# Up and gate projections of a feed-forward block, chunks 1 to 10, as seven quarter products instead of eight, with the block order up c, down c-1, gate c

## The chip, the core and the metric

The program runs on one core of one Trainium2 chip. The metric is the device time of one execution in microseconds (us).

## What is computed

Two stacked models run over one sequence of 512 tokens with 1024 features. The first is two layers of attention. The second is two layers, each with a feed-forward block, a recurrent mixer, a cross-attention over 256 memory rows and a second feed-forward block. The change is in the four feed-forward blocks:

```python
def rmsnorm(x, g):
    xf = x.astype(jnp.float32)
    y = xf * lax.rsqrt(jnp.mean(xf * xf, axis=-1, keepdims=True) + EPS)
    return (y * g.astype(jnp.float32)).astype(x.dtype)

def swiglu(h, w1, w3, w2):
    return (jax.nn.silu(h @ w1) * (h @ w3)) @ w2
...
        x = x + 0.5 * swiglu(rmsnorm(x, ffn1_norm[l]), ffn1_w1[l], ffn1_w3[l], ffn1_w2[l])
```

D_FF is 2816, that is 11 chunks of 256 hidden features. All data is float32.

## The kernel before

**Layout.** The residual `XT` lies transposed in SBUF: features on partitions, eight tiles of 128 features (`KD` = 8) by 512 tokens. Each product of two float32 matrices is made of three matmuls in the fp32r type: both operands are split into a high half (a rounded copy, written by ScalarE) and a low half (the rest, written by VectorE), and `split_products` (L254) issues high x high, high x low and low x high into the same sum. A matmul takes a stationary operand of 128 x 128 and streams 512 columns past it.

**Weights.** They come in 242 blocks of 128 x 2048 (1 MB), in the order of use. SP loads block g once the low half of block g-2 is done (`load_upto`, L208), since there are two raw buffers. ScalarE writes the high half once block g-2 has been used by TensorE (`split_hi`, L215), VectorE the low half (`split_lo`, L225). Semaphores `w_hi_done`, `w_lo_done` and `w_used` count these.

**Feed-forward.** `FeedForward` (L1463) runs four times, a stage each. A chunk c has an up block and a gate block (each: 2 tiles of hidden features x 8 tiles of inputs x 3 = 48 matmuls of 512 columns, `features_block`, L276) and a down block (8 output tiles x 2 x 3 = 48 matmuls). TensorE runs up 0, gate 0, then for c from 1 to 10: up c, gate c, down c-1, and then down 10. Up writes PSUM banks 0 and 1, gate banks 2 and 3, down banks 4 to 7, two output tiles (a pair) at a time, so pair 2 writes the banks of pair 0 and pair 3 those of pair 1.

**Beside it.** VectorE multiplies the up result by the row `R` of reciprocal norms (L1544), ScalarE applies silu (L1499), VectorE multiplies by `R` again (`weigh`, L1548) and by the gate result (L1553). ScalarE and VectorE split the product h into halves (L1503, L1557), and VectorE adds half of each pair of down results to `XT` (`add`, L1566). TensorE waits in `down` for the addition of two pairs earlier. At the start of a stage `rows.sums` and `rows.turn` are short groups of TensorE matmuls put between those of gate 0: they turn the sums of squares into `R`, with small operations of VectorE (`mean`, `refine`) and ScalarE (`root`, `row`) in between. GpSimd does nothing in these stages.

The order on each engine is that of the calls in `scalar`, `vector` and `tensor`: nothing reorders it.

## Time and profile before

| | |
|---|---|
| runs | 2985.59, 2987.79, 2988.18 us, median 2987.79 |
| profiled execution | span 2985.6 us, its time among the runs 2985.59 us |
| granted TensorE clock, mean | 0.998 |
| busy | PE 2956.7 us, weight loads 2426.5, DVE 1661.0, ACT 1134.2, POOL 71.8 |
| matmuls | 14146, each with a weight load of its own |
| chain that ended last | PE 87%, DVE 6%, ACT 5% |
| DMA queues | 25.5% of the 16 engines' span |
| weight blocks | 241 transfers of 1 MB, 4.8 us from issue to landing |

PE is TensorE, PEld its weight loads, DVE VectorE, ACT ScalarE, POOL GpSimd, SP the queue that issues transfers. A matmul's row in the timeline has its start and its own length, and lengths overlap, since matmuls are pipelined: the pace is read from one start to the next. A row that stands for several instructions sums their lengths. The four feed-forward stages take up about half of the span, from 734 to 1100, 1488 to 1852, 1852 to 2218 and 2605 to 2970 us.

### The profile page before, as it was taken

How to read it: one execution, taken by the hardware profiler on the slowest of the kernel's cores; microseconds unless marked ns; L12 is line 12 of the kernel's file. 1: busy time of each engine (PE TensorE's matmuls, PEld its weight loads, DVE VectorE, ACT ScalarE, POOL GpSimd, SP SyncE). 2: the span in 40 equal slices, each digit the busy share in tenths (PEclk: the TensorE clock that was granted, in tenths of full speed). 3: DMA queues.
4: the chain of work that ended last, by engine and by line, in shares of the span. 5: the costliest groups of instructions: out<-in, count | busy, mean ns of one | idle time of the engine just before them, and what ended most of it. 6: DMA issues, size and time to landing. Idle time of an engine off the chain costs nothing.

```text
span 2985.6 us, 33257 instructions
## 1 busy us (share of the span) xinstructions
PE 2956.7 (99%) x14146; PEld 2426.5 (81%) x14146; DVE 1661.0 (56%) x1901; ACT 1134.2 (38%) x1357; POOL 71.8 (2%) x84
## 2 busy tenths in 40 slices
PE   9999999999999999999999999999999999999998
PEld 7786877878888888888888888888888888888887
DVE  5656555566554564665645446545564665645455
ACT  5536446454222236434522223222236434422222
POOL 0000000000000000200000000000000300000000
PEclk9999999999999999999999999999999999999999
DMA  4121221212323232113222222222232023222221
GB/s 158 43 93 56 86 96 36 94 64 86 110 95 121 99 106 101 41 71 140 73 99 99 92 91 99 99 92 99 99 111 105 32 71 141 72 98 99 99 95 61
DMA packets 41923, 270.52 MB, mean 91 GB/s; under 512 B 5776, under 2 KB 6032, under 8 KB 10544
## 3 DMA queue, kind: packets, MB, share of 16 engines
q1 hardware_dynamic: 41776, 268.40, 25.5%
q8 instruction: 112, 1.84, 0.2%
q14 instruction: 35, 0.29, 0.0%
HBM read 266.22 MB, written 2.10 MB: 90 GB/s over the span
## 4 chain that ended last, share of the span: by engine, by line
PE 87%; DVE 6%; ACT 5%; issue 1%; DVEq 0%; POOL 0%; DMA 0%; ACTq 0%; SPq 0%; POOLq 0%
PE PS L257 26%; PE PS L259 26%; PE PS L258 26%; DVE w_lo L231 3%; ACT w_hi L223 3%; DVE XT L1566 2%; PE PS L2187 1%; PE PS L635 1%; PE PS L1155 1%; PE PS L1183 1%; PE PS L694 0%; PE PS L996 0%; PE PS L2167 0%; PE PS L2168 0%; ACT SP L741 0%
## 5 line engine op out<-in xcount | busy, mean ns | idle before, releaser
L223 ACT ACTIVATE w_hi<-w_raw 128x2048 fp32r<-128x2048 f32 x241 | 461.2, 1914 | 1125.6 <-PE PS L259 1125.4
L231 DVE TENSOR_TENSOR w_lo<-w_raw,w_hi 128x2048 fp32r<-128x2048 f32 x239 | 547.7, 2292 | 383.0 <-ACT w_hi L223 382.0
L257 PE MATMUL PS<-uh_b,w_hi 128*128 128x512 f32 x1312 | 511.7, 390 | 0.0
L259 PE MATMUL PS<-uh_b,w_lo 128*128 128x512 f32 x1312 | 510.6, 389 | 0.0
L258 PE MATMUL PS<-ul_b,w_hi 128*128 128x512 f32 x1312 | 510.5, 389 | 0.0
L257 PE MATMUL PS<-uh_a,w_hi 128*128 128x512 f32 x864 | 339.6, 393 | 1.1 <-DVE ul_a L583 0.7
L258 PE MATMUL PS<-ul_a,w_hi 128*128 128x512 f32 x864 | 336.4, 389 | 0.0
L259 PE MATMUL PS<-uh_a,w_lo 128*128 128x512 f32 x864 | 336.4, 389 | 0.0
L259 PEld LDWEIGHTS PS<-uh_b,w_lo 128*128 128x128 f32 x1312 | 246.3, 188 | 51.4
L258 PEld LDWEIGHTS PS<-ul_b,w_hi 128*128 128x128 f32 x1312 | 246.3, 188 | 50.8
L257 PEld LDWEIGHTS PS<-uh_b,w_hi 128*128 128x128 f32 x1312 | 246.3, 188 | 50.7
L257 PE MATMUL PS<-ff_h_hi,w_hi 128*128 128x512 f32 x704 | 278.9, 396 | 3.8
L258 PE MATMUL PS<-ff_h_lo,w_hi 128*128 128x512 f32 x704 | 274.3, 390 | 0.0
L259 PE MATMUL PS<-ff_h_hi,w_lo 128*128 128x512 f32 x704 | 274.0, 389 | 0.0
L1566 DVE SCALAR_TENSOR_TENSOR XT<-PS,XT 128x1024 f32<-128x1024 f32 x175 | 214.0, 1223 | 86.6 <-PE PS L259 85.7
L257 PE MATMUL PS<-w_hi,uh_a 128*128 128x512 f32 x640 | 252.7, 395 | 7.2 <-DVE ul_a L317 7.1
L258 PE MATMUL PS<-w_lo,uh_a 128*128 128x512 f32 x640 | 250.2, 391 | 0.0
L259 PE MATMUL PS<-w_hi,ul_a 128*128 128x512 f32 x640 | 250.0, 391 | 0.0
L1544 DVE TENSOR_TENSOR ff_a<-PS,R 128x1024 f32<-128x1024 f32 x44 | 53.9, 1225 | 253.2 <-PE PS L259 248.4
L257 PEld LDWEIGHTS PS<-uh_a,w_hi 128*128 128x128 f32 x864 | 162.3, 188 | 35.4 <-DVE ul_a L583 1.1
L259 PEld LDWEIGHTS PS<-uh_a,w_lo 128*128 128x128 f32 x864 | 162.2, 188 | 34.0
L258 PEld LDWEIGHTS PS<-ul_a,w_hi 128*128 128x128 f32 x864 | 162.3, 188 | 32.6
(346 smaller groups left out, 3770.1 us busy)
## 6 DMA issues: line engine op xcount, KB each, us to landing
w_raw<-in_weights SPq DMA_DIRECT2D x241, 1024.0 KB, 4.8
XT<-in_xT SPq DMA_DIRECT2D x8, 256.0 KB, 6.3
mem_raw<-in_mem SPq DMA_DIRECT2D x2, 1024.0 KB, 4.9
out<-XT SPq DMA_DIRECT2D x8, 256.0 KB, 2.0
bands<-in_bands SPq DMA_DIRECT2D x2, 768.0 KB, 6.4
mask_numbers<-in_masks SPq DMA_DIRECT2D x1, 1152.0 KB, 7.3
w_raw<-in_weights SPq DMA_DIRECT2D x4, 256.0 KB, 5.5
p_raw<-in_pT SPq DMA_DIRECT2D x2, 512.0 KB, 3.3
```

The source lines that it names most:

```text
L223: act.activation(self.hi[g % 2][:], self.raw[g % 2][:], ACT.Copy).then_inc(self.hi_done.sem, 1)
L231: dve.tensor_tensor(self.lo[g % 2][:], self.raw[g % 2][:], self.hi[g % 2][:], ALU.subtract).then_inc(self.lo_done.sem, 1)
L257: pe.matmul(out, sh, mh, start=first, stop=False)
L258: pe.matmul(out, sh, ml, start=False, stop=False)
L259: return pe.matmul(out, sl, mh, start=False, stop=last)
L635: i = pe.matmul(self.at[t], self.m.QT[0:HEAD + 2, h, t * P:(t + 1) * P], self.m.KT[0:HEAD + 2, h, 0:(t + 1) * P], start=True, stop=True)
L1155: i = pe.matmul(self.k.PS[odd * HEAD:(odd + 1) * HEAD, 7, j * P:SEQ], m.V[:, j, h * HEAD:(h + 1) * HEAD], m.PT[h % self.BUFFERS][:, PTOFF[ ...
L1183: i = pe.transpose(flat[:, a:a + P], self.S(h)[:, SOFF[t] + j * P:SOFF[t] + (j + 1) * P], self.k.ident)
L1544: dve.tensor_tensor(m.a[:], k.PS[:, 0:2, :], R, ALU.mult).then_inc(self.scaled.sem, 1)
L1566: i = dve.scalar_tensor_tensor(x, k.PS[:, b:b + 2, :], 0.5, x, ALU.mult, ALU.add)
L2187: i = pe.matmul(k.PS[:, b, a:a + 64], tile, right(tile, n), start=True, stop=True)
```

## The change

Weights of up and gate for chunks 1 to 10 lie in another order in their block: as four quarters a12, a11, a22 and a21 of 128 x 512 (half of the inputs by 128 of the 256 hidden features). GpSimd forms s3 = a11 + a21, s1 = a22 + a21 (over a21), s2 = s1 + a11 and s4 = s2 + a12 (`sums`), with three of them in one buffer `S`. ScalarE and VectorE split first the 1536 columns of a12, a11 and a22 (`hi_first`, `lo_first`), and, when the sums are there, the 1536 columns of `S` and the last 512 of the raw block (`hi_rest`, `lo_rest`). The activations have four combinations `T` as well, formed once in each stage from `xg`, the residual times the gain: two on GpSimd, two on VectorE, each 128 x 1024, each split into halves.

A block is then seven products of quarters, each 4 x 3 = 12 matmuls of 256 columns, into columns 0 to 255 of banks 0 to 3 (`paired`). Three of the seven are added by the hardware onto what a bank holds: a12 onto bank 0, a22 onto bank 2, s4 onto bank 3. In between ScalarE copies bank 0 once (`first_copy`) and VectorE reads the banks six times, 256 columns each (`first_sums`, `first_quarter`, `last_sums`), and so puts together the four quarters of the result in `m.a` (up) or `m.h` (gate). Up 0 and gate 0 stay as they were; gate 0 writes banks 4 and 5, and its `rows.sums` stands after the first group instead of the fourth.

The order of blocks is up c, down c-1, gate c, and the queues of ScalarE and VectorE are rewritten for it. Masks of a later stage come as bytes, without a conversion on VectorE, and some buffers lie elsewhere. Semaphores of the attention stages are used again under joined names.

```diff
+    def sums(self, pool, g, free):
+        raw = self.raw[g % 2]
+        a12, a11, a22, a21 = (raw[:, j * 512:(j + 1) * 512] for j in range(4))
+        s3, s2, s4 = (self.S[:, j * 512:(j + 1) * 512] for j in range(3))
+        pool.wait_ge(*self.loaded[g % 2].at(16 * (g // 2 + g % 2)))
+        pool.wait_ge(*free)
+        pool.tensor_tensor(s3, a11, a21, ALU.add)
+        pool.drain()
+        pool.tensor_tensor(a21, a22, a21, ALU.add)
+        pool.drain()
+        pool.tensor_tensor(s2, a21, a11, ALU.add)
+        pool.drain()
+        pool.tensor_tensor(s4, s2, a12, ALU.add).then_inc(self.summed.sem, 1)
+    def hi_first(self, act, g):
+        assert g == self.hi_next, g
+        self.hi_next += 1
+        act.wait_ge(*self.loaded[g % 2].at(16 * (g // 2 + g % 2)))
+        act.wait_ge(*self.used.at(g - 1))
+        act.activation(self.hi[g % 2][:, 0:1536], self.raw[g % 2][:, 0:1536], ACT.Copy).then_inc(self.hi_first_done.sem, 1)
+    def hi_rest(self, act, g):
+        act.wait_ge(*self.summed.at(self.paired[g] + 1))
+        act.activation(self.hi2[g % 2][:], self.S[:], ACT.Copy)
+        act.activation(self.hi[g % 2][:, 1536:], self.raw[g % 2][:, 1536:], ACT.Copy).then_inc(self.hi_done.sem, 1)
...
+    def lo_rest(self, dve, g):
+        dve.wait_ge(*self.hi_done.at(g + 1))
+        dve.tensor_tensor(self.lo2[g % 2][:], self.S[:], self.hi2[g % 2][:], ALU.subtract)
+        dve.tensor_tensor(self.lo[g % 2][:, 1536:], self.raw[g % 2][:, 1536:], self.hi[g % 2][:, 1536:], ALU.subtract)\
+           .then_inc(self.lo_done.sem, 1)
...
     def up(self, c):
         return self.g0 + 3 * c - (1 if c else 0)
     def gate(self, c):
-        return self.up(c) + 1
+        return self.up(c) + (2 if c else 1)
     def down(self, c):
-        return self.up(c + 1) + 2 if c + 1 < NCHUNK else self.end - 1
+        return self.up(c + 1) + 1 if c + 1 < NCHUNK else self.end - 1
...
+    def gpsimd(self, pool):
+        w, T = self.k.w, self.T
+        pool.wait_ge(*self.gained.at(4))
+        pool.tensor_tensor(T.wide[:, 0], self.gained_part(self.B11), self.gained_part(self.B12), ALU.subtract).then_inc(self.t_pool.sem, 1)
+        pool.wait_ge(*self.gained.at(KD))
+        pool.tensor_tensor(T.wide[:, 1], self.gained_part(self.B12), self.gained_part(self.B22), ALU.subtract).then_inc(self.t_pool.sem, 1)
+        for c in range(1, NCHUNK):
+            w.sums(pool, self.up(c), w.lo_done.at(self.gate(c - 1) + 1) if c > 1 else self.rows.summed.at(1))
+            w.sums(pool, self.gate(c), w.lo_done.at(self.up(c) + 1))
...
+        def gained(c):
+            if c == 0:
+                act.wait_ge(*self.incoming.x.at(KD))
+                act.wait_ge(*w.used.at(self.g0))
+            act.activation(m.xg[:, c, :], k.XT[:, c, :], ACT.Copy, scale=self.incoming.gain(c)).then_inc(self.gained.sem, 1)
...
+        def first_copy(n, to, free):
+            act.wait_ge(*free)
+            act.wait_ge(*self.products.at(6 * n + 1))
+            act.activation(to[:, 1, 0:256], k.PS[:, 0, 0:256], ACT.Copy).then_inc(self.first_copied.sem, 1)
...
+        for c in range(4):
+            gained(c)
         w.split_hi(act, self.g0 + 1)
+        for c in range(4, KD):
+            gained(c)
+        t_high(0)
+        t_high(1)
+        w.hi_first(act, self.g0 + 2)
+        t_high(2)
         self.rows.root(act)
-        w.split_hi(act, self.g0 + 2)
+        t_high(3)
         self.rows.row(act)
+        w.hi_rest(act, self.g0 + 2)
         silu(0)
         for c in range(1, NCHUNK):
-            w.split_hi(act, self.up(c) + 1)
             if c == 1:
                 high(0)
-            w.split_hi(act, self.gate(c) + 1)
+            w.split_hi(act, self.down(c - 1))
+            first_copy(2 * c - 2, m.a, self.gated.at(c))
+            w.hi_first(act, self.gate(c))
+            w.hi_rest(act, self.gate(c))
             silu(c)
-            w.split_hi(act, self.down(c - 1) + 1)
+            if c + 1 < NCHUNK:
+                w.hi_first(act, self.up(c + 1))
+                first_copy(2 * c - 1, m.h, self.h_lo.at(c))
+                w.hi_rest(act, self.up(c + 1))
+            else:
+                first_copy(2 * c - 1, m.h, self.h_lo.at(c))
+                w.split_hi(act, self.down(c))
             high(c)
...
+        def first_sums(n, to):
+            dve.wait_ge(*self.first_copied.at(n + 1))
+            dve.wait_ge(*self.products.at(6 * n + 2))
+            dve.tensor_tensor(to[:, 0, 256:512], bank[1], to[:, 1, 0:256], ALU.subtract).then_inc(self.reads.sem, 1)
+            dve.drain()
+            dve.wait_ge(*self.products.at(6 * n + 3))
+            dve.tensor_tensor(to[:, 1, 256:512], bank[2], to[:, 0, 256:512], ALU.add).then_inc(self.reads.sem, 1)
+            dve.drain()
+            dve.wait_ge(*self.products.at(6 * n + 4))
+            dve.tensor_tensor(to[:, 1, 256:512], to[:, 1, 256:512], bank[3], ALU.subtract).then_inc(self.reads.sem, 1)
+        def first_quarter(n, to, by):
+            dve.wait_ge(*self.products.at(6 * n + 5))
+            dve.tensor_tensor(to[:, 0, 0:256], bank[0], by, ALU.mult).then_inc(self.reads.sem, 1)
+        def last_sums(n, g, to):
+            dve.wait_ge(*self.products.at(6 * n + 6))
+            dve.tensor_tensor(to[:, 1, 0:256], bank[2], to[:, 0, 256:512], ALU.add).then_inc(self.reads.sem, 1)
+            w.wait_used(dve, g)
+            dve.drain()
+            dve.tensor_tensor(to[:, 0, 256:512], bank[3], to[:, 0, 256:512], ALU.subtract).then_inc(self.reads.sem, 1)
+            dve.drain()
...
+        dve.wait_ge(*self.t_pool.at(1))
+        dve.wait_ge(*self.gained.at(KD))
+        dve.tensor_tensor(T.wide[:, 2], self.gained_part(self.B22), T.wide[:, 0], ALU.add).then_inc(self.t_dve.sem, 1)
+        dve.drain()
+        dve.tensor_tensor(T.wide[:, 3], self.gained_part(self.B21), T.wide[:, 2], ALU.subtract).then_inc(self.t_dve.sem, 1)
+        t_low(0)
         self.rows.mean(dve)
+        t_low(1)
         self.rows.refine(dve)
-        w.split_lo(dve, self.g0 + 2)
+        w.lo_first(dve, self.g0 + 2)
+        t_low(2)
         dve.wait_ge(*self.rows.row_ready.at(1))
-        scale(0)
+        w.wait_used(dve, self.up(0))
+        dve.tensor_tensor(m.a[:], k.PS[:, 0:2, :], R, ALU.mult).then_inc(self.scaled.sem, 1)
+        t_low(3)
+        w.lo_rest(dve, self.g0 + 2)
         weigh(0)
         for c in range(1, NCHUNK):
+            up, gate = 2 * c - 2, 2 * c - 1
             if c == 1:
-                gate(0)
-            else:
-                add(c - 2, 3)
-            w.split_lo(dve, self.up(c) + 1)
-            if c == 1:
-                low(0)
-            scale(c)
-            w.split_lo(dve, self.gate(c) + 1)
-            weigh(c)
+                w.wait_used(dve, self.gate(0))
+                dve.wait_ge(*self.weighed.at(1))
+                dve.tensor_tensor(m.h[:], k.PS[:, 4:6, :], m.a[:], ALU.mult).then_inc(self.gated.sem, 1)
+            low(c - 1)
+            first_sums(up, m.a)
+            w.split_lo(dve, self.down(c - 1))
+            first_quarter(up, m.a, k.R[:, 0:256])
+            last_sums(up, self.up(c), m.a)
+            dve.tensor_tensor(m.a[:, 0, 256:512], m.a[:, 0, 256:512], k.R[:, 256:512], ALU.mult)
+            dve.tensor_tensor(m.a[:, 1, :], m.a[:, 1, :], k.R[:], ALU.mult)
+            dve.drain()
+            dve.sem_inc(self.scaled.sem, 1)
+            w.lo_first(dve, self.gate(c))
+            add(c - 1, 0)
+            w.lo_rest(dve, self.gate(c))
             if self.aside and c == 8:
                 self.aside.take(dve)
-            gate(c)
-            w.split_lo(dve, self.down(c - 1) + 1)
-            add(c - 1, 0)
+            weigh(c)
             add(c - 1, 1)
-            low(c)
             add(c - 1, 2)
+            if c + 1 < NCHUNK:
+                w.lo_first(dve, self.up(c + 1))
+            add(c - 1, 3)
+            first_sums(gate, m.h)
+            if c + 1 < NCHUNK:
+                w.lo_rest(dve, self.up(c + 1))
+            else:
+                w.split_lo(dve, self.down(c))
+            first_quarter(gate, m.h, m.a[:, 0, 0:256])
+            last_sums(gate, self.gate(c), m.h)
+            flat = [x[:].rearrange("p a n -> p (a n)")[:, 256:1024] for x in (m.h, m.a)]
+            dve.tensor_tensor(flat[0], flat[0], flat[1], ALU.mult).then_inc(self.gated.sem, 1)
             if self.floors and c in (6, 7, 8, 9):
                 self.floors.vector(dve, c - 6)
-        add(NCHUNK - 2, 3)
+        low(NCHUNK - 1)
...
+        def product(g, name, moving, bank, fresh):
+            for j in range(4):
+                i = split_products(pe, k.PS[:, bank, 0:256], w.operand(g, name, j), moving(j), fresh and j == 0, j == 3, not fresh)
+            return i
...
+        def paired(n, g):
+            done = self.products.sem
+            pe.wait_ge(*w.lo_first_done.at(w.paired[g] + 1))
+            if n:
+                pe.wait_ge(*self.reads.at(6 * n - 2))
+            product(g, "a11", raw(self.B11), 0, True).then_inc(done, 1)
+            w.ready(pe, g)
+            if n == 0:
+                pe.wait_ge(*self.t_lo.at(3))
+            product(g, "s2", combined(2), 1, True).then_inc(done, 1)
+            if n:
+                pe.wait_ge(*self.reads.at(6 * n - 1))
+            product(g, "s3", combined(1), 2, True).then_inc(done, 1)
+            if n:
+                pe.wait_ge(*self.reads.at(6 * n))
+            product(g, "s1", combined(0), 3, True).then_inc(done, 1)
+            pe.wait_ge(*self.first_copied.at(n + 1))
+            product(g, "a12", raw(self.B21), 0, False).then_inc(done, 1)
+            if n == 0:
+                pe.wait_ge(*self.t_lo.at(4))
+            pe.wait_ge(*self.reads.at(6 * n + 2))
+            product(g, "a22", combined(3), 2, False).then_inc(done, 1)
+            pe.wait_ge(*self.reads.at(6 * n + 3))
+            product(g, "s4", raw(self.B22), 3, False).then_inc(w.used.sem, 1)
         features_block(pe, w, self.up(0), self.u, lambda f: k.PS[:, f, :], ready=self.u_ready)
-        features_block(pe, w, self.gate(0), self.u, lambda f: k.PS[:, 2 + f, :], hooks={(0, 3): self.rows.sums, (1, 2): self.rows.turn})
+        features_block(pe, w, self.gate(0), self.u, lambda f: k.PS[:, 4 + f, :], hooks={(0, 0): self.rows.sums, (1, 2): self.rows.turn})
+        pe.wait_ge(*self.scaled.at(1))
         for c in range(1, NCHUNK):
-            pe.wait_ge(*self.scaled.at(c))
-            features_block(pe, w, self.up(c), self.u, lambda f: k.PS[:, f, :])
-            pe.wait_ge(*self.gated.at(c))
-            features_block(pe, w, self.gate(c), self.u, lambda f: k.PS[:, 2 + f, :])
+            paired(2 * c - 2, self.up(c))
             down(c - 1)
+            paired(2 * c - 1, self.gate(c))
         down(NCHUNK - 1)
...
+def paired_blocks(a):
+    n = a.shape[2] // 256
+    q = a.reshape(DEPTH, 2, 4, P, n, 2, P).transpose(0, 4, 3, 5, 1, 2, 6)[:, :, :, :, ::-1]
+    return q.reshape(DEPTH, n, P, BLK)
...
+        up, gate = paired_blocks(a[n + "_w1_2"]), paired_blocks(a[n + "_w3_2"])
         for c in range(1, NCHUNK):
-            order += [up[:, c], gate[:, c], down[:, c - 1]]
+            order += [up[:, c], down[:, c - 1], gate[:, c]]
```

How the queues move. VectorE, between the end of the up block of a chunk and the second addition of a down pair. The first row is the last read (before: the only read) of the up result, behind the wait for the up block's last matmul. `w_lo` is a low half of weights, `ff_a` and `ff_h` are `m.a` and `m.h`, `XT` rows are additions. Before:

```order
L1544 TENSOR_TENSOR ff_a<-PS,R 128x1024 [waits w_used]
L231 TENSOR_TENSOR w_lo_68<-w_raw_64,w_hi_66 128x2048 [waits w_hi_done]
L1548 TENSOR_TENSOR ff_a<-ff_a,R 128x1024 [waits ff_silu]
L1553 TENSOR_TENSOR ff_h<-PS,ff_a 128x1024 [waits ff_weighed,w_used]
L231 TENSOR_TENSOR w_lo_67<-w_raw_63,w_hi_65 128x2048 [waits w_hi_done]
L1566 SCALAR_TENSOR_TENSOR XT<-PS,XT 128x1024 [waits ff_pair] x2
```

Now:

```order
L1678 TENSOR_TENSOR ff_a<-PS,ff_a 128x256 [waits w_used]
L1731 TENSOR_TENSOR ff_a<-ff_a,R 128x256
L1732 TENSOR_TENSOR ff_a<-ff_a,R 128x512
L219 TENSOR_TENSOR w_lo_68<-w_raw_64,w_hi_66 128x1536 [waits heads_sq_done_w_hi_first]
L1696 SCALAR_TENSOR_TENSOR XT<-PS,XT 128x1024 [waits ff_pair]
L224 TENSOR_TENSOR w_lo_1_161<-w_S,w_hi_1_156 128x1536 [waits w_hi_done]
L225 TENSOR_TENSOR w_lo_68<-w_raw_64,w_hi_66 128x512
L1683 TENSOR_TENSOR ff_a<-ff_a,R 128x1024 [waits ff_silu]
L1696 SCALAR_TENSOR_TENSOR XT<-PS,XT 128x1024 [waits ff_pair] x2
```

The down block now runs on TensorE straight behind the up block, so this whole list falls within it, and the second addition stands behind the gate weights' low halves and the second multiplication by `R`.

VectorE, at the end of the first stage: from the last reads of gate 10 to the additions of down 10 (`w_lo_68` with 2048 columns is the next stage's first block). Before:

```order
L1553 TENSOR_TENSOR ff_h<-PS,ff_a 128x1024 [waits ff_weighed,w_used]
L231 TENSOR_TENSOR w_lo_67<-w_raw_63,w_hi_65 128x2048 [waits w_hi_done]
L1566 SCALAR_TENSOR_TENSOR XT<-PS,XT 128x1024 [waits ff_pair] x2
L1557 TENSOR_TENSOR ff_h_lo_186<-ff_h,ff_h_hi_184 128x1024 [waits ff_h_hi]
L1566 SCALAR_TENSOR_TENSOR XT<-PS,XT 128x1024 [waits ff_pair]
L1566 SCALAR_TENSOR_TENSOR XT<-PS,XT 128x1024 [waits w_used]
```

Now:

```order
L1675 TENSOR_TENSOR ff_h<-PS,ff_h 128x256 [waits heads_z_out_ff_products]
L1678 TENSOR_TENSOR ff_h<-PS,ff_h 128x256 [waits w_used]
L1754 TENSOR_TENSOR ff_h<-ff_h,ff_a 128x768
L1687 TENSOR_TENSOR ff_h_lo_189<-ff_h,ff_h_hi_187 128x1024 [waits ff_h_hi]
L286 TENSOR_TENSOR w_lo_68<-w_raw_64,w_hi_66 128x2048 [waits w_hi_done]
L1696 SCALAR_TENSOR_TENSOR XT<-PS,XT 128x1024 [waits ff_pair] x2
```

Before, additions of down 9 stand between the gate's product and the low half of h; now nothing of a down block does.

## Rows read from the trace of the kernel before

**Rows 1.** The page, busy time, share and instructions of TensorE
```profile
PE 2956.7 (99%) x14146; PEld 2426.5 (81%) x14146; DVE 1661.0 (56%) x1901; ACT 1134.2 (38%) x1357; POOL 71.8 (2%) x84
```
**Rows 2.** Timeline of VectorE (start, length, both us): the up result of neighbouring chunks
```profile
802.13 1.22 DVE L1544 TENSOR_TENSOR ff_a<-PS,R 128x1024 f32<-128x1024 f32 x1 [6.58 <-PE PS L259]
835.15 1.23 DVE L1544 TENSOR_TENSOR ff_a<-PS,R 128x1024 f32<-128x1024 f32 x1 [6.58 <-PE PS L259]
```
**Rows 3.** Timeline of PE: first matmul of gate 10, first matmul of down 9
```profile
1066.14 0.39 PE L257 MATMUL PS<-uh_a,w_hi 128*128 128x512 f32 x1
1077.02 0.39 PE L257 MATMUL PS<-ff_h_hi,w_hi 128*128 128x512 f32 x1
```
**Rows 4.** Timeline of PE: the memory keys, with 182 matmuls between these two
```profile
1373.40 0.28 PE L257 MATMUL PS<-mem_hi,w_hi 128*128 128x256 f32 x1
1395.36 0.28 PE L257 MATMUL PS<-mem_hi,w_hi 128*128 128x256 f32 x1
```
**Rows 5.** Timelines: VectorE's additions of down 9, PE's first matmuls of pair 2
```profile
1081.44 2.45 DVE L1566 SCALAR_TENSOR_TENSOR XT<-PS,XT 128x1024 f32<-128x1024 f32 x2
...
1082.71 0.50 PE L257 MATMUL PS<-ff_h_hi,w_hi 128*128 128x512 f32 x1
1083.05 0.39 PE L258 MATMUL PS<-ff_h_lo,w_hi 128*128 128x512 f32 x1
```
**Rows 6.** Timeline of VectorE behind the end of gate 10
```profile
1077.22 1.23 DVE L1553 TENSOR_TENSOR ff_h<-PS,ff_a 128x1024 f32<-128x1024 f32 x1 [5.44 <-PE PS L259]
1079.23 2.29 DVE L231 TENSOR_TENSOR w_lo<-w_raw,w_hi 128x2048 fp32r<-128x2048 f32 x1 [0.79 <-ACT w_hi L223]
```
**Rows 7.** Groups of VectorE by form (count, busy us, mean ns, idle before)
```profile
L231 DVE TENSOR_TENSOR w_lo<-w_raw,w_hi 128x2048 fp32r<-128x2048 f32 x239 | 547.7, 2292 | 383.0 <-ACT w_hi L223 382.0
...
L1548 DVE TENSOR_TENSOR ff_a<-ff_a,R 128x1024 f32<-128x1024 f32 x44 | 53.7, 1221 | 4.9 <-ACT ff_a L1499 4.6
```
**Rows 8.** Timeline of VectorE: two operations with a drain between
```profile
750.34 0.16 DVE L165 TENSOR_TENSOR scratch<-scratch,sums 128x4 f32<-128x4 f32 x1
750.59 0.16 DVE L167 SCALAR_TENSOR_TENSOR rt<-scratch,rt 128x4 f32<-128x4 f32 x1
```
**Rows 9.** Groups of ScalarE by form
```profile
L223 ACT ACTIVATE w_hi<-w_raw 128x2048 fp32r<-128x2048 f32 x241 | 461.2, 1914 | 1125.6 <-PE PS L259 1125.4 <-DMA w_raw<-in_weights 0.3
...
L1499 ACT ACTIVATE ff_a<-ff_a 128x1024 f32<-128x1024 f32 x44 | 45.9, 1044 | 0.1
...
L1499 ACT ACT_TABLE_LOAD x8 | 10.3, 1283 | 0.1
```
**Rows 10.** Two lines of the recurrence, length ns min/median/max
```profile
L2000 POOL TENSOR_TENSOR E<-E,Kf x56: 721/840/1262, 1227.7 to 2388.6; 128x256 f32<-128x256 f32 x56
...
L2079 DVE TENSOR_TENSOR E<-E,Q x56: 410/426/1144, 1227.6 to 2395.2; 128x256 f32<-128x256 f32 x56
```
**Rows 11.** The page, transfers: KB each, us from issue to landing
```profile
w_raw<-in_weights SPq DMA_DIRECT2D x241, 1024.0 KB, 4.8
```
**Rows 12.** Timelines of PE and ScalarE at the starts of stages 1 to 3
```profile
734.69 0.50 PE L257 MATMUL PS<-uh_a,w_hi 128*128 128x512 f32 x1 [0.39 <-DVE w_lo L231]
...
742.05 0.62 ACT L308 ACTIVATE sq<-XT 128x512 f32<-128x512 f32 x1
...
1489.97 1.90 ACT L223 ACTIVATE w_hi<-w_raw 128x2048 fp32r<-128x2048 f32 x1
...
1501.49 0.95 PE L346 MATMUL PS<-ones,total 128*128 128x1 f32 x8
...
1863.43 0.64 ACT L308 ACTIVATE sq<-XT 128x512 f32<-128x512 f32 x1 [0.16 <-DVE total L326]
...
1866.15 0.95 PE L346 MATMUL PS<-ones,total 128*128 128x1 f32 x8
```
**Rows 13.** Timeline of PE at the program's start, with ten matmuls between
```profile
7.14 0.77 PE L257 MATMUL PS<-w_hi,uh_a 128*128 128x512 f32 x1 [7.14 <-DVE ul_a L317]
...
11.97 0.47 PE L259 MATMUL PS<-w_hi,ul_a 128*128 128x512 f32 x1
```

122 lines of the change are left out of this document (86 added, 36 removed).

## The prediction

> **What bounds the kernel now.** I read the page first, then the DVE and PE timelines of one chunk, then durations by form, then the start of each feed-forward stage. TensorE works 99% of the span [rows 1], so time comes off only if its stream of matmuls gets shorter, or goes on if it has to wait. A chunk (one up, one gate, one down block, 144 matmuls) repeats every 33.02 us [rows 2]. 48 matmuls of 512 columns take 1077.02 - 1066.14 = 10.88 us [rows 3], 0.2267 us each, so three blocks are 32.64 us; the other 0.38 us is one stop of PE at the third pair of the down block. There VectorE's addition starts at 1081.44, is done near 1082.67, and PE goes on at 1082.71 [rows 5] (it waits because pair 2 writes the banks that pair 0's addition reads). The first gap after such a stop is 0.34 instead of 0.23 [rows 5]: a stop costs 0.04 + 0.12 us beyond the wait. So VectorE already touches the path at one place, with little to spare. I name time from the start of the up block of chunk c as T.
>
> **Gain of the seven products.** A block now has 7 x 4 x 3 = 84 matmuls of 256 columns instead of 48 of 512. The memory keys of cross-attention are matmuls of just this form: from 1373.40 to 1395.36 there are 183 steps [rows 4], 0.1200 us each, weight load included. A block becomes 84 x 0.1200 = 10.08 us, 0.80 us less (7.4%, not the 12.5% of the columns, since each matmul has some 13 ns that don't scale). 80 blocks: **-64 us** on PE alone. Three blocks are now 31.04 us. PE's waits ahead of the products cost nothing where they are met; I check the late ones below.
>
> **Prices.** VectorE: 2048 columns 2.29 us, 1024 columns 1.22 [rows 7], hence 0.15 + 1.045 per 1000: 1536 columns 1.76, 768 columns 0.95, 512 columns 0.69, 256 columns 0.42 (the rows have 0.41 to 0.43 at 256 [rows 10]). The next row starts 0.08 before the end of one (1079.23 + 2.29 against 1081.44 [rows 5, 6]), and 0.09 after it where a drain stands between [rows 8]. After a block's last matmul starts VectorE 0.20 us past the time at which the next block starts (1077.22 against 1077.02 [rows 3, 6]). ScalarE: 2048 columns 1.91, 1024 columns 1.04 [rows 9], so 1536 columns 1.48. A GpSimd addition of 512 columns isn't in the trace: the 256 column one takes 0.72 at best [rows 10], so at most 1.44, and by its column part alone at least 1.2; I take 1.3.
>
> **Steady chunk: the new stop.** The down block starts at T+10.08 and its pair 3 at T+18.24 (36 matmuls x 0.2267 later). Pair 3 needs the addition of pair 1, and VectorE's queue ahead of that has grown. From the end of the up block (T+10.28): last bank read 0.51 with drain, two multiplications by R 0.34 and 0.78, first 1536 columns of the gate block's low half 1.68, addition 0 1.14, the sums' low half 1.68, the rest 0.61, weigh 1.14, addition 1 1.22. That is 9.10 us: T+19.38, PE resumes at 19.43. The stop is 1.19 + 0.12 = 1.31 us, with no other cost counted. ScalarE feeds these in time: high half of 1536 columns ends at T+11.8, the rest at T+13.7, silu at T+14.7. So the chunk is at least 31.04 + 1.31 = 32.35 us: of the 1.98 us that could be won (0.80 twice, and the old stop) only 0.67 is left.
>
> **GpSimd beside VectorE.** The sums of gate block c (four additions of 512 columns, each with two SBUF inputs, a drain between) can start when its raw block has landed, 4.8 us [rows 11] after the low half of the up block is ready at about T-1.4, hence T+3.5. VectorE then runs the low half of h until T+4.0. In the one place of before where GpSimd and VectorE both do such additions, VectorE's 256 column ones take from 0.41 to 1.14, and GpSimd's from 0.72 to 1.26 [rows 10]: they hold each other up. Placed one after the other: GpSimd 1 and 2 to T+6.6, then the down block's low half (VectorE, 2.3 us) to T+8.9, GpSimd 3 to 10.2, GpSimd 4 to 11.5, while the multiplication by R wants to begin at T+10.79. It is 0.7 us late, and everything behind it with it, since nothing between it and addition 1 has slack. Bounds of this delay: 0 (no hold-up) and 1.4 (slowest GpSimd, fourth addition caught between the two multiplications). I take 0.7. The Trainium skill, page "SBUF — State Buffer", section "SBUF: two separate sides", says that GpSimd and a VectorE operation with two SBUF inputs take the shared port pair as a lock for the whole instruction; "GPSIMD Engine Reference", section 3.1, has 4.50 us for a GpSimd addition of 2048 columns, from which I estimate 1.24 for 512. By these two the delay would be 0.6 and the total some 4 us below the sum here; rows 10 agree with the lock, but as alternation, not as proof of a whole instruction.
> Chunk: 32.35 + 0.70 = 33.05 us against 33.02. 40 chunks: **+1 us** (-27 without hold-up, +29 at the upper bound).
>
> Other waits of the products have room: ScalarE's copy of product 1 (behind the high half of h and 1.9 us of the down block's) ends at T+4.9, needed at 5.76; VectorE's read of product 3 at T+5.9, needed at 7.2; in the gate block by 2.1 and 1.7 us. The gate block's sums are ready at T+11.6, used at 11.8, and could be 1.3 us later. SP's queue waits for the same low halves as before and has over 3 us.
>
> **Exit, 4 stages.** Down 9 now stands ahead of gate 10, so nothing covers the way from gate 10 to down 10: 0.20, last read 0.51, product with 768 columns 0.95, high half 1.04, low half 1.22, three handings-over of 0.04, restart 0.12: 4.15 us. Down 10 loses its old 0.38. **+15 us**.
>
> **Entry, 4 stages.** New ahead of chunk 1: eight scaled copies, four high halves (ScalarE), two combinations (GpSimd), two combinations and four low halves (VectorE). ScalarE comes free 8.0 us after up 0 starts in the first stage (742.67 against 734.69), 4.0 in the second (1491.87 against 1501.49 - 60 x 0.2267 = 1487.89; the fourth repeats it), 11.5 in the third (1864.07 against 1852.55) [rows 12]. First stage, from up 0's start, nobody held up: copies (0.62 each) to 13.0, second GpSimd combination to 15.4, VectorE's to 18.0, high halves and the 1536 columns of block up 1 to 18.9, table load and root to 20.4 (1.28 is the load [rows 9]), refine to 21.3. PE's turn of the norm is due after 81 matmuls and 0.95, at 19.3: 2.0 us late. Then VectorE has 7.7 us up to the low half of the sums (29.0, product 2 of up 1 due at 26.8: 2.2 late), then weigh, gate, high half, down 0's high half and the copy, 5.7 us (34.7, product 5 due at 33.4: 1.4 late). Together 5.6. In the second and fourth 2.5 each, since the turn is on time, in the third 9.2: 20 us. If GpSimd's sums of up 1, which start with the row sums at 12.5, alternate with VectorE's additions, 3.8 to 4.6 us more in each: 37. I take **+30 us**, nearer the alternation since rows 10 show it.
>
> Masks that arrive as bytes save one conversion on VectorE in chunk 8 of the first stage, and the floors' operations only change their buffers: both lie in VectorE's idle time in the gate half of a chunk, so I cost them at nothing.
>
> **Sum.** +1 + 15 + 30 = +46 us. The profiled execution's time is 2985.6, the lowest of the three; the median is 2987.8. Forecast 2987.8 + 46 = **3034 us**. A measurement of this kernel can tell about 0.2% (6 us) from no change.
>
> **Rivals.**
> 1. *Engines don't hold each other up* (the stretched 256 column operations came from something else, such as waits within the recurrence). Chunks -27, exit +15, entry +20: +8, 2996 us. For it: the rows are of strided tiles. Against: both engines stretch in the same 6 us.
> 2. *VectorE reaches addition 1 in time*, so the products' gain stays: chunk 31.04, 40 x -1.98 = -79, +15 +20: 2944 us, faster. It decides when the nine operations behind the up block take under 8.0 us instead of 9.1. For it: five of the nine have interpolated sizes. Against: 7.5 of the 9.1 us are halves and additions of sizes close to those in the rows, and they only need to be additive. Less of the same, with half of the stop gone and a small entry, ends around no change.
> 3. *TensorE's clock falls in the new gaps.* At the program's start, after 7.14 us idle, eleven gaps from 7.14 to 11.97 are 0.44 us [rows 13], the 1.2 GHz level. If each of four exits and the longest entries brought such a stretch: 2.5 us each at exit, as much at entries, +10 to +20: 3050 us. Against: no gap of 4 us is in the trace to tell.
>
> **Chances.** Forecast 0.57, rival 1 0.18, rival 2 and its weaker forms 0.13, rival 3 0.12. Range: 2985 to 3070. Below it lies rival 2; above it only the upper bounds of hold-up, entry and clock together (3080). Faster by over 0.2%: 0.13; within 0.2%: 0.07 (rival 1 with a cheaper entry, weak rival 2); slower: 0.80.
>
> **What would show it.** Products 0.120 us apart; one stop of 1.3 to 2.7 us ahead of pair 3 in each down block of chunks 0 to 9, ended by the addition of pair 1 on VectorE; chunk period near 33; stretched multiplications by R beside GpSimd's third and fourth addition; a gap of 4.1 us ahead of down 10 released by the low half of h; 6 to 14 us more from up 0 to the end of up 1. Wrong if the pair 3 stop is absent, if the products' pace isn't 0.120, or if a stop sits within the products (the copy of product 1, the sums).

## The result, and the profile of the changed kernel

The changed kernel takes **3060.7 us** (median of 4 runs, 3057.9 to 3064.1) against 2987.9 before: ratio **1.0247**, 95% interval [1.0235, 1.0259], 73 us slower. The forecast was 3034, its range 2985 to 3070. The sign was right, the loss was 73 us where I had +46.

The profiled execution has a span of 3059.3 us and a mean granted clock of 0.991 (before: 0.998). The page's busy times of TensorE and of the two engines that got the new work, which answer to [rows 1]:

```profile
PE 2916.4 (95%) x17026; PEld 2522.4 (82%) x17026; DVE 2049.2 (67%) x2604; ACT 1311.8 (43%) x1645; POOL 631.4 (21%) x412
```

TensorE has less to do than before and is idle for 143 us in place of 29. What it waited for (us in total, times, longest):

```profile
PE PS L312 <- DVE XT L1696: 60.1, 46, 1.5
PE PS L428 <- DVE rt L168: 18.1, 5, 7.8
PE PS L312 <- issue: 16.1, 4, 4.0
PE PS L312 <- DVE ff_a L1664: 10.2, 4, 4.0
PE PS L312 <- ACT ff_a L1596: 8.2, 8, 1.4
```

These are five places: the additions of the down block (every chunk), the turn of the norm (entry), the gap ahead of down 10 (exit), and two kinds of stop within the products. The last two are of the kind that the prediction named as a sign of being wrong. None lies in a steady chunk: of ScalarE's eight four are at the entries and four beside the floors, and VectorE's four are all beside the floors.

**The steady chunk.** The first matmuls of two neighbouring down blocks of the first stage (PE), against [rows 2, 3]:

```profile
843.89 0.40 PE L312 MATMUL PS<-ff_h_hi,w_hi 128*128 128x512 f32 x1
876.76 0.40 PE L312 MATMUL PS<-ff_h_hi,w_hi 128*128 128x512 f32 x1
```

The period is 32.87 us. From 895.21 to 909.49 the matmuls of the gate block and of the up block behind it are 119 steps of 0.1200 us. The rest of the path is VectorE's, behind the end of the up block, and ends with the stop ahead of pair 3:

```profile
877.54 0.86 DVE L1731 TENSOR_TENSOR ff_a<-ff_a,R 128x256 f32<-128x256 f32 x1
878.33 0.68 DVE L1732 TENSOR_TENSOR ff_a<-ff_a,R 128x512 f32<-128x512 f32 x1
879.12 1.76 DVE L219 TENSOR_TENSOR w_lo<-w_raw,w_hi 128x1536 fp32r<-128x1536 f32 x1
880.80 1.22 DVE L1696 SCALAR_TENSOR_TENSOR XT<-PS,XT 128x1024 f32<-128x1024 f32 x1
881.93 1.75 DVE L224 TENSOR_TENSOR w_lo<-w_S,w_hi 128x1536 fp32r<-128x1536 f32 x1
883.60 0.68 DVE L225 TENSOR_TENSOR w_lo<-w_raw,w_hi 128x512 fp32r<-128x512 f32 x1
884.20 1.22 DVE L1683 TENSOR_TENSOR ff_a<-ff_a,R 128x1024 f32<-128x1024 f32 x1
885.33 2.35 DVE L1696 SCALAR_TENSOR_TENSOR XT<-PS,XT 128x1024 f32<-128x1024 f32 x2
```
```profile
886.61 0.50 PE L312 MATMUL PS<-ff_h_hi,w_hi 128*128 128x512 f32 x1 [1.50 <-DVE XT L1696]
```

Not one of these rows has an idle time in brackets: VectorE goes from 877.54 to the addition of pair 1 (885.33 to 886.5) without a break, and TensorE stops 1.9 us between starts in place of 0.23. The multiplication at 877.54 takes 0.86 us where 256 columns take 0.42. Beside it GpSimd's third and fourth sum:

```profile
873.52 3.16 POOL L199 TENSOR_TENSOR w_S<-w_raw 128x512 f32<-128x512 f32 x1
876.82 1.30 POOL L201 TENSOR_TENSOR w_S<-w_S,w_raw 128x512 f32<-128x512 f32 x1
```

The fourth ends at 878.12, 11.4 us after the up block's first matmul; the prediction had 11.5.

**Exit and entry.** The low half of h and the first matmul of down 10 in stage 1, and the granted clock behind it (windows of 2 us; the clock is the number ahead of the last two):

```profile
1111.61 1.22 DVE L1687 TENSOR_TENSOR ff_h_lo<-ff_h,ff_h_hi 128x1024 fp32r<-128x1024 f32 x1 [1.12 <-ACT ff_h_hi L1591]
...
1112.93 0.47 PE L312 MATMUL PS<-ff_h_hi,w_hi 128*128 128x512 f32 x1 [4.03 <-issue]
```
```profile
1114.00:1116.00 2.00, 2.00 (x6) 1.51 (x6) 1.70 (x1) 0.00 (x0) 0.00 (x0) 0.50 0.00 0
1116.00:1118.00 2.00, 2.00 (x8) 1.63 (x7) 0.39 (x1) 0.00 (x0) 0.00 (x0) 0.74 0.45 152
```

PE stood still 4.3 us between starts and went on 0.1 us after the low half of h was done, as forecast, though the view names no releaser. It then ran at the lower level: from its first matmul to the end down 10 took 12.6, 13.7, 12.6 and 12.5 us in the four stages, against 11.3 before with a stop of 0.38 in it. (The 14.0 in the expectations below counts in 1.5 us in which the matmul behind the fourth waits for ScalarE.) The turn of the norm at the entries of the first three stages (PE; the fourth is as the second):

```profile
759.54 0.48 PE L428 MATMUL PS<-ident,rt 128*128 128x128 f32 x1 [5.47 <-DVE rt L168]
...
1535.06 0.32 PE L428 MATMUL PS<-ident,rt 128*128 128x128 f32 x1 [1.70 <-DVE rt L168]
...
1917.90 0.47 PE L428 MATMUL PS<-ident,rt 128*128 128x128 f32 x1 [7.83 <-DVE rt L168]
```

**What I had at nothing: the floors.** VectorE behind gate 9 in stage 1, and the product of up 10 that waits:

```profile
1070.55 0.96 DVE L1754 TENSOR_TENSOR ff_h<-ff_h,ff_a 128x768 f32<-128x768 f32 x1
1071.43 1.29 DVE L1916 TENSOR_TENSOR lb_exp<-lb_exp,lb_sum 128x512 f32<-128x512 f32 x2
1072.79 0.69 DVE L1918 TENSOR_TENSOR lb_sum<-lb_exp 128x512 f32<-128x512 f32 x1
1073.40 1.52 DVE L1919 TENSOR_SCALAR lb<-lb,flag 128x512 f32<-128x512 f32 x1
1075.00 1.63 DVE L1921 TENSOR_TENSOR lb_sum<-lb_sum,lb_exp 128x512 f32<-128x512 f32 x1
1076.55 1.49 DVE L1922 TENSOR_SCALAR lb<-lb,flag 128x512 f32<-128x512 f32 x1
1078.12 2.13 DVE L1687 TENSOR_TENSOR ff_h_lo<-ff_h,ff_h_hi 128x1024 fp32r<-128x1024 f32 x1
1080.17 0.41 DVE L1661 TENSOR_TENSOR ff_a<-PS,ff_a 128x256 f32<-128x256 f32 x1
1080.67 0.43 DVE L1664 TENSOR_TENSOR ff_a<-PS,ff_a 128x256 f32<-128x256 f32 x1
```
```profile
1081.15 0.58 PE L312 MATMUL PS<-TB_hi,w_hi 128*128 128x256 f32 x1 [4.03 <-DVE ff_a L1664]
```

The floors' operations stand between the gated product (L1754) and the low half of h (L1687), and behind that are the reads of banks 1 and 2 for up 10. PE stopped 4 us within up 10, and matmuls behind it were at the lower clock. In chunks 6 and 7 it is ScalarE's part of the floors that costs: a table load and one operation (968.94 to 971.30 in chunk 6) stand between the high half of h and the copy of the next up block's first product:

```profile
973.42 0.39 PE L312 MATMUL PS<-uh_a,w_hi 128*128 128x256 f32 x1 [1.42 <-ACT ff_a L1596]
```

The four periods that hold floors in stage 1 are 34.92, 34.14, 34.62 and 39.39 us, in stage 3 34.91, 34.10, 34.68 and 38.47, with 32.86 elsewhere: 22 us over the two stages.

**Account.** From the first matmul of up 0 to the end of down 10 the four stages are 26.2, 11.1, 28.0 and 10.5 us longer, 76 together (the rest of the program gives back 2 to 3). By place, out of the same timeline of PE: steady chunks -0.16 x 40 = -6, the first period of a stage +3, three other long periods +2, entry +32 (up 0 to down 0 takes 42.5, 38.6, 45.7 and 38.6 against 33.3 without a stop), exit 4 x (4.2 + 12.8 - 11.3) = +23, floors +22: 76. Of the entry's 32 the stops are 26; the other 6 are matmuls at the lower clock behind them.

### The profile page after: what moved, and what is told of

Its sections match the earlier page's. It is cut to its first block, busy times and chain, and to the rows that moved or that the text cites. A ratio compares the mean times of both kernels' runs of the same rounds, so it can differ in the third digit from the quotient of the medians.

```text
span 3059.3 us, 41157 instructions
## 1 busy us (share of the span) xinstructions
PE 2916.4 (95%) x17026; PEld 2522.4 (82%) x17026; DVE 2049.2 (67%) x2604; ACT 1311.8 (43%) x1645; POOL 631.4 (21%) x412
## 4 chain that ended last, share of the span: by engine, by line
PE 73%; DVE 17%; ACT 4%; DVEq 3%; issue 2%; DMA 0%; POOL 0%; SPq 0%; ACTq 0%; POOLq 0%
PE PS L312 22%; PE PS L314 21%; PE PS L313 21%; DVE XT L1696 3%; DVE w_lo L224 2%; DVE w_lo L219 2%; DVE ff_a L1683 2%; DVE w_lo L286 1%; PE PS L2379 1%; PE PS L690 1%; PE PS L1210 1%; DVEq L1733 1%; PE PS L1238 1%; ACT w_hi L278 1%; DVE ff_a L1731 1%
## 5 line engine op out<-in xcount | busy, mean ns | idle before, releaser
L286 DVE TENSOR_TENSOR w_lo<-w_raw,w_hi 128x2048 fp32r<-128x2048 f32 x159 | 379.7, 2388 | 293.1 <-ACT w_hi L278 292.2
L312 PE MATMUL PS<-uh_b,w_hi 128*128 128x256 f32 (+1 forms) x1072 | 343.9, 321 | 5.5 <-ACT ff_a L1596 5.5
L314 PE MATMUL PS<-uh_b,w_lo 128*128 128x256 f32 (+1 forms) x1072 | 342.0, 319 | 0.0
L313 PE MATMUL PS<-ul_b,w_hi 128*128 128x256 f32 (+1 forms) x1072 | 342.0, 319 | 0.0
L312 PE MATMUL PS<-uh_a,w_hi 128*128 128x512 f32 (+1 forms) x784 | 284.8, 363 | 3.8 <-ACT ff_a L1596 2.8
L313 PE MATMUL PS<-ul_a,w_hi 128*128 128x512 f32 (+1 forms) x784 | 281.3, 359 | 0.0
L314 PE MATMUL PS<-uh_a,w_lo 128*128 128x512 f32 (+1 forms) x784 | 281.1, 359 | 0.0
L312 PE MATMUL PS<-TA_hi,w_hi 128*128 128x256 f32 x960 | 272.2, 283 | 8.5 <-DVE ff_a L1664 5.1
L313 PE MATMUL PS<-TA_lo,w_hi 128*128 128x256 f32 x960 | 271.8, 283 | 0.0
L314 PE MATMUL PS<-TA_hi,w_lo 128*128 128x256 f32 x960 | 271.8, 283 | 0.0
L1696 DVE SCALAR_TENSOR_TENSOR XT<-PS,XT 128x1024 f32<-128x1024 f32 x175 | 209.8, 1218 | 27.4 <-PE PS L314 27.4
```

Of the source, the lines that this page charges most:

```text
L286: dve.tensor_tensor(self.lo[g % 2][:], self.raw[g % 2][:], self.hi[g % 2][:], ALU.subtract).then_inc(self.lo_done.sem, 1)
L312: pe.matmul(out, sh, mh, start=first, stop=False, skip_group_check=onto)
L313: pe.matmul(out, sh, ml, start=False, stop=False, skip_group_check=onto)
L314: return pe.matmul(out, sl, mh, start=False, stop=last, skip_group_check=onto)
L1696: i = dve.scalar_tensor_tensor(x, k.PS[:, b:b + 2, :], 0.5, x, ALU.mult, ALU.add)
```

## The experiments

Times are medians; the kernel before ran beside each on the same chip (2986.3 to 2987.3). "The changed kernel" is 3060.7.

**1. VectorE's order, one addition moved up** (`e1_add`).

```diff
             add(c - 1, 0)
+            add(c - 1, 1)
             w.lo_rest(dve, self.gate(c))
...
             weigh(c)
-            add(c - 1, 1)
             add(c - 1, 2)
```

> The changed kernel with one edit: VectorE's addition of pair 1 of down c-1 stands straight behind that of pair 0, ahead of the last lo split of gate c and of the product with R. Theory (VectorE's order sets the stop): the stop of 1.9 us that TensorE makes ahead of pair 3 of every down block falls to about 0, the period of a chunk from 32.86 to 31.1 to 31.4 us, and the kernel is 60 to 70 us faster than the changed one, 2990 to 3000 us. Rival (VectorE has no idle time left and its whole list is late): the stop moves to the second product of gate c, whose lo split is now 2.3 us later, the period stays at 32.6 to 32.9, and the time moves by less than 12 us.

Measured: **3026.1 us** (ratio 1.0132 [1.0117, 1.0147]), 35 us less than the changed kernel: the direction of the theory, half its size. The period fell to 32.3, not to 31.1. The stop ahead of pair 3 was gone, but another showed up ahead of the next up block. TensorE at the first matmul of the next up block:

```profile
896.60 0.36 PE L312 MATMUL PS<-uh_a,w_hi 128*128 128x256 f32 x1 [0.81 <-DVE ff_h L1671]
```

L1671 reads bank 0 for the gate's first quarter. In VectorE's queue it stood behind the low half of the next up block's sums (L224, 893.76), which waited 1.82 us for ScalarE's half of what GpSimd sums. So the place counts, and there was more than one such place.

**2. GpSimd's sums left out** (`e2_nosums`).

```diff
-        pool.tensor_tensor(s3, a11, a21, ALU.add)
-        pool.drain()
-        pool.tensor_tensor(a21, a22, a21, ALU.add)
-        pool.drain()
-        pool.tensor_tensor(s2, a21, a11, ALU.add)
-        pool.drain()
-        pool.tensor_tensor(s4, s2, a12, ALU.add).then_inc(self.summed.sem, 1)
+        pool.memset(self.S[:] if self.paired[g] % 20 == 0 else self.S[:, 0:8], 0.0).then_inc(self.summed.sem, 1)
```

> The changed kernel without GpSimd's four additions of weight quarters ahead of each product group: a memset of 8 columns stands there (of all 1536 in the first block of a stage), so s2, s3 and s4 are not computed and hold zeros, and the fourth quarter of the block stays the a21 of the input. Theory (GpSimd's additions hold VectorE's up): VectorE's 256-column product of L1731 goes from 0.70 to about 0.42 us and the lo splits from 2.39 to 2.29, the period of a chunk from 32.86 to 32.35 us, the entry of each stage is 1 to 3 us shorter, and the kernel is 20 to 35 us faster than the changed one, 3025 to 3040 us. Rival (the two engines do not hold each other up, the stretched rows are only records): the period stays at 32.8 to 32.9 us, and the time within 5 us of the changed kernel's 3061.

Measured: **3014.8 us** (1.0093 [1.0078, 1.0108]), 46 us less, more than either expected. The steady period is 32.43 us (forecast without hold-up: 32.35), the turn waits 7.2 us in all in place of 18.1, up 0 to down 0 takes 38.7, 35.3, 41.9 and 35.3 us (14 less over the four stages), and the four floor periods are 34.1, 33.7, 33.7 and 33.1. With the sums goes also ScalarE's wait for them, which this run can't tell apart from the hold-up at the entry. In the steady chunk it can: nothing in VectorE's list there waited, and the 0.43 us of the period are the 0.43 of L1731 (853 ns at the median with the sums, 425 without). VectorE's multiplication by R by form, of the changed kernel and of this one:

```profile
L1731 DVE TENSOR_TENSOR ff_a<-ff_a,R 128x256 f32<-128x256 f32 x40 | 28.2, 704 | 3.7
```
```profile
L1725 DVE TENSOR_TENSOR ff_a<-ff_a,R 128x256 f32<-128x256 f32 x40 | 17.0, 425 | 3.7
```

**3. The floors moved within the queues** (`e3_floors`).

```diff
-            if self.floors and c in (6, 7, 8, 9):
-                self.floors.vector(dve, c - 6)
         low(NCHUNK - 1)
...
+            if self.floors and c in (6, 7, 8, 9):
+                self.floors.vector(dve, c - 6)
             if c + 1 < NCHUNK:
                 w.lo_first(dve, self.up(c + 1))
...
-            high(c)
             if self.floors and c in (6, 7):
                 self.floors.scalar(act, c - 6)
+            high(c)
```

> The changed kernel with the memory scores' work moved within the two queues: floors.vector stands behind the low half of h (ahead of the next block's first lo split) in place of ahead of it, and floors.scalar ahead of the high half of h in place of behind it. Theory (the floors delay the first copy and with it the products): the periods of chunks 6 to 10 in stages 1 and 3, now 34.9, 34.1, 34.6 and 39.4 us, fall to 32.9 to 33.9, the stop of 4.0 us near 1081 us and the half clock behind it are gone, and the kernel is 15 to 24 us faster than the changed one, 3037 to 3046 us. Rival (these periods are longer because of what the floors read from and write to the memory banks, wherever they stand in the queues): the periods stay over 34 us and the time moves by less than 5 us.

Measured: **3045.5 us** (1.0196 [1.0179, 1.0213]), 15 us less, at the low end of the theory. The periods in stage 1 are now 32.83, 32.85, 33.95 and 34.55. The stop at 1081 is gone. So 15 of the floors' 22 us were a matter of place; the run doesn't say what the remaining 7 are.

**4. TensorE kept busy at the exit** (`e4_fill`).

```diff
             paired(2 * c - 1, self.gate(c))
+        for j in range(18):
+            pe.matmul(k.PS[:, 1, :], self.u[0][:, j % KD, 0:P], self.u[0][:, j % KD, :], start=True, stop=True)
         down(NCHUNK - 1)
```

> The changed kernel with 18 products of 512 columns, whose result nobody reads, in TensorE's queue ahead of down 10, where it stood idle for 4.3 us. Theory (the idle stretch lets the clock fall): the clock stays at its upper level there, down 10 takes 10.9 to 11.0 us in place of 12.6 to 14.0 in all four stages, and the kernel is 7 to 10 us faster than the changed one, 3051 to 3054 us. Rival (down 10 is long for another reason, such as a late split or a memory bank): it stays at 12.6 to 14.0 us and the time is the changed kernel's, within 3 us.

Measured: **3054.9 us** (1.0228 [1.0213, 1.0244]), 6 us less, a little under the theory's 7 to 10. The two intervals of the ratio overlap, so the time alone is weak evidence; the trace is clear. The granted clock stays at 1.00 where it had fallen, and down 10 took 11.0 us in each of the four stages, 7 us less together: the clock was what had made it long.

```profile
1114.00:1116.00 2.00, 2.00 (x10) 1.66 (x9) 1.66 (x2) 0.00 (x0) 0.00 (x0) 1.00 0.37 41
```

**5. The order alone, with eight products** (`e8_order`): the kernel before, its blocks in the order up c, down c-1, gate c, and the queues of ScalarE and VectorE rewritten to match. TensorE's part:

```diff
-            order += [up[:, c], gate[:, c], down[:, c - 1]]
+            order += [up[:, c], down[:, c - 1], gate[:, c]]
...
             features_block(pe, w, self.up(c), self.u, lambda f: k.PS[:, f, :])
-            pe.wait_ge(*self.gated.at(c))
-            features_block(pe, w, self.gate(c), self.u, lambda f: k.PS[:, 2 + f, :])
             down(c - 1)
+            features_block(pe, w, self.gate(c), self.u, lambda f: k.PS[:, 2 + f, :])
         down(NCHUNK - 1)
```

> The kernel before, with its eight products of 512 columns, in the changed kernel's order of the blocks: up c, down c-1, gate c, and down 10 straight behind gate 10. No GpSimd sums, no combinations T. Theory (the order has a price of its own, at the exit): the period of a chunk stays at 32.64 us, TensorE stands 4.0 to 4.5 us ahead of down 10 in each of the four stages and down 10 then runs 1.3 to 2.7 us longer at the lower clock: 18 to 28 us slower than before, 3005 to 3016 us. Rival (the gap at the exit belongs to the seven products' longer list of sums): at most 1.5 us a stage, within 6 us of before's 2988.

Measured: **3008.0 us** (1.0075 [1.0058, 1.0092]), 21 us slower than before: the order has its own price, and it is at the exit. PE waits and the first matmul of down 10:

```profile
PE PS L257 <- issue: 14.8, 4, 3.7
```
```profile
1092.78 0.76 PE L257 MATMUL PS<-ff_h_hi,w_hi 128*128 128x512 f32 x1 [3.71 <-issue]
```

The period is 33.02 us, as before, not the 32.64 I wrote: the stop of 0.38 stayed. Down 10 takes 12.4 to 13.9 us.

**6. Another block between** (`e5_last`): the last blocks of a stage are up 10, gate 10, down 9, down 10. The other queues of the last chunk follow this order, with down 9's additions behind gate 10.

```diff
-            order += [up[:, c], down[:, c - 1], gate[:, c]]
+            order += [up[:, c], down[:, c - 1], gate[:, c]] if c + 1 < NCHUNK else [up[:, c], gate[:, c], down[:, c - 1]]
...
             paired(2 * c - 2, self.up(c))
-            down(c - 1)
+            if c + 1 < NCHUNK:
+                down(c - 1)
             paired(2 * c - 1, self.gate(c))
+        down(NCHUNK - 2)
         down(NCHUNK - 1)
```

> The changed kernel with the last three blocks of a stage in the order up 10, gate 10, down 9, down 10. Theory (TensorE stands idle ahead of down 10 because nothing lies between gate 10 and it): the gap of 4.0 us goes, down 10 takes 10.9 to 11.3 in place of 12.6 to 14.0, and one stop of 1 to 2 us appears between up 10 and gate 10, where the banks of the one are read for the other: 14 to 24 us faster than the changed kernel, 3037 to 3047 us. Rival (up 10 and gate 10 cannot follow each other closely, since ScalarE's copy and VectorE's sums of up 10 must be done first): the stop there is 4 us or more and the time within 5 us of the changed kernel's.

Measured: **3028.6 us** (1.0143 [1.0127, 1.0158]), 32 us less, 8 more than the upper end. The gap (4.2), the clock behind it (some 1.6) and also the stop of down 9 ahead of pair 3 (1.7) are gone in each stage, since the gate's low halves no longer stand among its additions. The stop I expected between up 10 and gate 10 did not come.

**7. The row statistics first at the entry** (`e6_rows`).

```diff
+        self.rows.root(act)
         t_high(0)
...
-        self.rows.root(act)
         t_high(3)
...
         w.split_lo(dve, self.g0 + 1)
+        self.rows.mean(dve)
+        self.rows.refine(dve)
         dve.wait_ge(*self.t_pool.at(1))
...
         t_low(0)
-        self.rows.mean(dve)
         t_low(1)
-        self.rows.refine(dve)
```

> The changed kernel with the row statistics (the mean, the root and its refinement that TensorE's turn waits for) ahead of the T combinations in VectorE's and ScalarE's queues at the entry of each stage. Theory (T's work delays the rows, and they the turn): the waits for rt of 5.5, 1.7 and 7.8 us at 759.5, 1535.1 and 1917.9 us fall under 1.5 us, up 1 does not wait longer for T, and the kernel is 8 to 18 us faster than the changed one, 3043 to 3053 us. Rival (the list of VectorE and ScalarE at the entry is full, and its end sets the time): the wait moves to the second product of up 1 and the time within 4 us of the changed kernel's.

Measured: **3062.5 us** (1.0258 [1.0243, 1.0273]): no gain, as the rival had it. The turn is on time, and the up result of chunk 0, now behind it all, is late instead. PE waits:

```profile
PE PS L312 <- DVE ff_a L1716: 18.8, 4, 7.6
...
PE PS L428 <- DVE rt L168: 1.4, 1, 1.4
```

Where the rival put the wait at the second product of up 1, most of it is at the first read of chunk 0's result. 18.1 us of one wait became 18.8 of another: at the entry VectorE has too much to do in either order.

**8. The second place of experiment 1** (`e9_quarter`, on top of `e1_add`).

```diff
+            first_quarter(gate, m.h, m.a[:, 0, 0:256])
             if c + 1 < NCHUNK:
                 w.lo_rest(dve, self.up(c + 1))
             else:
                 w.split_lo(dve, self.down(c))
-            first_quarter(gate, m.h, m.a[:, 0, 0:256])
```

> The kernel e1_add with one more edit: VectorE's read of bank 0 for the gate's first quarter (the product with a) stands ahead of the last lo split of the next up block. In e1_add this split waited 1.8 us for ScalarE's split of GpSimd's sums (893.76), and TensorE waited behind the read (896.60, a start 1.1 us late) for bank 0. Theory (the queue order again, now behind GpSimd's sums): that stop goes, the period of a chunk falls from 32.3 to 31.1 to 31.6 us, and the kernel is 25 to 40 us faster than e1_add, 2986 to 3001 us. Rival (the sums of GpSimd themselves are late, whatever stands behind them): the stop moves by one product to the second one of the up block, the period stays over 31.9 us and the time over 3015.

Measured: **3022.6 us** (1.0117 [1.0102, 1.0132]), 3.5 us less than `e1_add`, which is hardly beyond its own spread (3016 to 3023). The period fell to 31.9, less than expected; against that the third floor period of stage 1 rose from 34.1 to 35.4, and down 10 took 13.6 to 13.7 us in three stages in place of 12.6. Neither account holds as written, though the time is in the rival's range: the stop moved, but back, to the addition of pair 0:

```profile
880.13 0.50 PE L312 MATMUL PS<-ff_h_hi,w_hi 128*128 128x512 f32 x1 [0.58 <-DVE XT L1696]
```

**9. Everything together** (`e7_all`): the edits of `e9_quarter`, `e3_floors` and `e5_last`, and

```diff
+            add(c - 1, 0)
             w.lo_first(dve, self.gate(c))
-            add(c - 1, 0)
             add(c - 1, 1)
```

> The changed kernel with four edits of the queues: those of e9_quarter, of e3_floors and of e5_last, and the addition of pair 0 of down c-1 ahead of the first lo split of gate c (in e9_quarter the last stop of a steady chunk, 0.73 us ahead of pair 2, waits for this addition). The row statistics stay where the change has them. Theory (the change's loss sits in the order of VectorE's and ScalarE's queues, not in the seven products): the period of a chunk is 31.1 to 31.4 us, the savings add up (38 of e9, 20 to 27 of the stop ahead of pair 2, 15 of the floors, 32 of the exit), and the kernel runs 2940 to 2965 us, faster than both. Rival (each saved wait comes back as another, as with e9_quarter after e1_add): the period stays at 31.9 us and the time between 2975 and 2990.

Measured: **2996.9 us** (1.0034 [1.0021, 1.0046]): 64 us less than the changed kernel, and still slower than before, outside both ranges. Where no floors stand the period is 31.3 to 32.3 us, as the rival had it. Beside the entry, which this run left as it was, two places were left: ScalarE's copy of the up block's first product, behind the hi split of the down block (24 waits), and the floors, which now stand ahead of the gate's reads:

```profile
PE PS L312 <- ACT ff_a L1596: 9.5, 24, 1.1
...
PE PS L312 <- DVE ff_h L1666: 18.8, 6, 4.2
```

**10. The entry emptied** (`e10_wide`, on top of `e7_all`): chunk 1 has eight products again, all four additions for T are on GpSimd, and T is split during chunk 1. The order of the blocks:

```diff
-        order = [up[:, 0], gate[:, 0]]
+        order = [up[:, 0], gate[:, 0], up[:, 1], down[:, 0], gate[:, 1]]
...
-        for c in range(1, NCHUNK):
+        for c in range(2, NCHUNK):
             order += [up[:, c], down[:, c - 1], gate[:, c]] if c + 1 < NCHUNK else [up[:, c], gate[:, c], down[:, c - 1]]
```

> The kernel e7_all with chunk 1 as eight products of wide blocks like chunk 0, so that the combinations T are split in the slack of chunk 1 and their additions stand on GpSimd alone; the seven products begin with chunk 2. Theory (the entry is too full for T): the entry of 33 us over the four stages falls to under 8, chunk 1 costs 1.6 us more in each stage, and the kernel is 15 to 27 us faster than e7_all. Rival (the entry's time is the row statistics' own, or T is late in chunk 1 as well): the time is within 6 us of e7_all's.

Measured: **2999.5 us** (1.0043 [1.0029, 1.0057]), by its number the rival. The trace says otherwise: down 0 starts 768.4 us after the span's start in place of 776.7, and what the four entries take beyond their matmuls falls from 32 us to 4, as the theory had it. Chunk 1 gives it back at two places that my new order of chunk 1 had made. Stage 3, PE:

```profile
1902.81 0.80 PE L312 MATMUL PS<-ff_h_hi,w_hi 128*128 128x512 f32 x1 [3.42 <-DVE XT L1707]
...
1923.48 0.35 PE L312 MATMUL PS<-uh_b,w_hi 128*128 128x256 f32 x1 [1.37 <-issue]
```

**11. The places that were left** (`e11_slots`, on top of `e10_wide`; in the cut: ScalarE's swap, VectorE's chunk 1, the floors in pieces. Beside these the floors' reciprocal is cut in two, their data is fetched earlier, and up 2 waits later for the gate's product).

```diff
+            first_copy(2 * c - 4, m.a, self.gated.at(c))
             if c + 1 < NCHUNK:
                 w.split_hi(act, self.down(c - 1))
-            first_copy(2 * c - 4, m.a, self.gated.at(c))
...
+                t_low(0)
+                t_low(1)
+                t_low(2)
                 w.wait_used(dve, self.up(1))
                 dve.tensor_tensor(m.a[:], k.PS[:, 0:2, :], R, ALU.mult).then_inc(self.scaled.sem, 1)
+                t_low(3)
+                add(0, 0)
                 w.split_lo(dve, self.gate(1))
+                add(0, 1)
                 weigh(1)
-                add(0, 0)
...
+        one = {(4, 1): ["max"], (5, 0): ["less max"], (6, 0): ["sum"], (7, 0): ["recip 0"], (7, 1): ["less 1"],
+               (8, 0): ["recip 1"], (8, 1): ["less 0"], (9, 0): ["by 0", "by 1", "total"], (9, 1): ["rest", "on"]}
```

> The kernel e10_wide with what its trace showed late. (a) In chunk 1 the addition of pair 0 stands ahead of the gate's lo split and T's lo splits ahead of the product with R, since TensorE stopped 3.0 to 3.6 us ahead of pair 2 of down 0 and then ran at the lower clock; and up 2 waits for the gate's product only ahead of its third product, not its first (1.5 us a stage). (b) The floors' sixteen operations are cut into pieces of at most 1.7 us and stand in two idle places of VectorE in chunks 4 to 9 instead of in blocks of up to 7 us in chunks 6 to 9. (c) ScalarE's first copy of an up block stands ahead of the hi split of the down block. Theory (what is left of the loss is the places of these operations, and each is worth its stop): (a) 20 to 28 us, (b) 12 to 18, (c) 5 to 15, together 37 to 61: 2938 to 2962 us, faster than before by over 0.8%. Rival (VectorE is full, and each operation that is moved makes another late): 2980 us or more.

Measured: **2950.0 us**, ratio **0.9880 [0.9863, 0.9896]** to the kernel before: 36 us faster than it, 111 faster than the changed kernel. Two neighbouring down blocks of the first stage (PE), and what TensorE still waits for within the feed-forward:

```profile
831.43 0.40 PE L312 MATMUL PS<-ff_h_hi,w_hi 128*128 128x512 f32 x1
862.49 0.40 PE L312 MATMUL PS<-ff_h_hi,w_hi 128*128 128x512 f32 x1
```
```profile
PE PS L312 <- DVE ff_h L1675: 9.2, 8, 2.6
PE PS L312 <- DVE w_lo L225: 8.0, 9, 2.9
...
PE PS L428 <- DVE rt L168: 3.4, 2, 2.0
```

The period is 31.06 us, three blocks without a stop (31.04 by the forecast's pace). 14 of the 28 periods from chunk 2 on are this one, the others go up to 32.4, and their mean is 31.4. From chunk 2 on GpSimd's sums and VectorE's work for the seven products are still there; chunk 1's eight products and T's move to GpSimd are experiment 10's.

## Why the forecast was near, and where it failed

- **Gain of the seven products** (-64 us): right, 0.1200 us a matmul in the trace. In the changed kernel stops take its place; experiment 11 collects the forecast's 1.96 us a chunk (0.80 twice and the old stop) in half of its periods, and 1.6 in the mean.
- **Steady chunk** (33.05 us): 32.86 measured. The mechanism is the one forecast, VectorE's list up to the addition of pair 1; moving only that addition takes 35 us off. Its parts: 32.43 without GpSimd's sums, so 0.43 us of hold-up where I took 0.70, and 32.35 without it was right to 0.1.
- **Rival 1** (no hold-up) is out by experiment 2. **Rival 2** (VectorE in time) did not happen in the changed kernel, but its period of 31.04 is what the same work gives in a better order, in half of experiment 11's periods.
- **Exit** (+15): the gap is 4.2 us, 4.15 worked out. The term came to +23, because the lower clock followed each gap (experiment 4). That was **rival 3**, which I had as an alternative at 0.12 where it acts along with the forecast; at exits and entries together it comes to some 13 us, within the 10 to 20 that I gave it. Experiments 5 and 6 show that gap and clock come and go with the order of the blocks. Its only basis, the pace of 0.44 us at the program's start [rows 13], was thin: the granted clock there reads 1.00, and the same pace at a granted 0.50 is only in the new trace (0.43 us from start to start at 1878).
- **Entry** (+30): +32, and that this is so near is in part luck. The stops are 26 us, and 6 are rival 3's lower clock behind them, which the forecast did not count. Without the sums the entry costs 18 (20 forecast without hold-up), so 14 go with them where I took 10. By stage it is 9, 5, 12 and 5, two of them just under the 6 to 14 that I named. Experiment 7 rules out one other order of the list, and experiment 10, which takes T out of the entry, takes the cost with it.
- **The step that failed**: "both lie in VectorE's idle time in the gate half of a chunk, so I cost them at nothing". The floors cost 22 us. The idle time is there in sum, but not where the floors stand: between the gated product and the low half of h VectorE has 1.1 us to spare (its wait for the high half), the floors put 0.7 to 6.6 us there, and on ScalarE up to 2.4 us ahead of its copy. The first reads of the next up block are behind. I had listed their room (0.86 and 1.3 us) some lines above, and did not set the floors against it. Moved as in experiment 3, 15 us of it goes; without GpSimd's sums the eight periods exceed the others by 10, since the sums stretch the floors' operations too.
- What the sum had wrong is the floors (+22 in place of 0) and the clock at the exit (+8); the entry is 2 over, the chunks 2 under, and the rest of the program gives back 2 to 3. All of it together is 27 us above the forecast, and near the upper end of the range.

I did not try a version without the combinations T, or the sums on another engine. How much of the 14 us that the entry loses with the sums is hold-up, and how much the wait for the sums themselves, stays open.

## What to carry to other kernels

Ask of each operation that shares a queue with the critical work how much room the next read of a bank has behind it; idle time over a chunk is no cover. An edit that frees one stop shows the next one, so read the trace after each: nine orders of nearly the same work here span 3063 to 2950 us. And where the last step of a loop loses the block that hid its hand-over, count the gap and then the slower clock behind it.

## What the hardware showed beyond that

- **GpSimd and VectorE.** A GpSimd addition of 512 columns takes 1.30 us where VectorE has nothing under way as it starts (876.82), and 3.16 (873.52) behind a split that VectorE had begun at 873.00 and that took 2.53 us: 2.0 us up to the end of the split, and 1.15 more. The other way round, VectorE's multiplication that begins at 877.54, within GpSimd's addition, ends 0.3 us after it. The Trainium skill, page "SBUF — State Buffer", section "SBUF: two separate sides", has this as a lock held for the whole instruction by whichever engine starts first; the trace agrees, better than with the alternation that the forecast leaned to.
- VectorE's operations with one operand in PSUM are not touched: the read of bank 2 (L1664) has a mean of 425 ns with the sums and 425 without, the additions 1218 and 1216. Those with SBUF operands alone go from 425 to 704 and from 684 to 846. Operations with one tensor and a scalar are held up too (L1919, which runs twice: 480 ns in experiment 2, 1523 in the changed kernel).
- A wait of 3.7 to 4.0 us in TensorE's stream was followed by the 1.2 GHz level (a granted clock of 0.50) at every exit of the changed kernel and of experiment 5, and experiment 4's products, which nobody reads, kept the 2.4 GHz level (1.00). The stop of 1.9 us between starts in every steady chunk was not followed by it.
